# The last dilated key tile is projected directly behind the other three, ahead of the first gate chunk

**Profiler page.** The page is one execution under the profiler, slowest core; times in us unless marked ns, Lnnn a source line. Parts: engine busy times, 40 slices in busy tenths (PEclk is TensorE's granted clock), DMA queues, the critical chain, the costliest instruction groups (busy, mean ns, idle before and its releaser), DMA issues.

```text
span 468.4 us, 5415 instructions; the slowest of 8 cores (456.3 to 468.4 us)
## 1 busy us (share of the span) xinstructions
PE 433.3 (93%) x2112; PEld 354.6 (76%) x2112; DVE 305.6 (65%) x335; ACT 261.8 (56%) x300; POOL 0.2 (0%) x4
## 2 busy tenths in 40 slices
PE   1999999999999999999999799998895999997994
PEld 0888788778777878897887577787674888877883
DVE  2992335477734544896834966988646599888692
ACT  4952484435553555553635559758455687667661
POOL 0000000000000000000000000000000000000000
PEclk9999999999999999999999799999998999998998
DMA  7960147241100032134317469698938799999931
GB/s 201 314 198 0 43 137 225 85 141 52 45 1 0 1 114 74 46 106 146 127 45 228 141 203 317 181 352 275 327 86 323 243 326 326 344 339 339 350 156 45
DMA packets 18488, 82.01 MB, mean 175 GB/s; under 512 B 2432, under 2 KB 2688, under 8 KB 14112
## 3 DMA queue, kind: packets, MB, share of 16 engines
q1 hardware_dynamic: 18464, 81.68, 53.4%
HBM read 80.68 MB, written 0.52 MB: 173 GB/s over the span
## 4 chain that ended last, share of the span: by engine, by line
PE 68%; DMA 11%; DVE 11%; ACT 5%; issue 3%; DVEq 0%; SPq 0%; ACTq 0%
PE ps L615 19%; PE ps L597 12%; PE ps L865 9%; PE ps L731 7%; DMA w_raw<-weights_in 7%; PE ps L908 7%; PE ps L646 5%; DMA w2a_raw<-weights_in 4%; PE ps L679 4%; DVE w_lo L1198 3%; PE ps L664 2%; ACT w_hi L951 2%; PE ps L687 2%; DVE e L1294 1%; DVE wx_lo L1198 1%
## 5 line engine op out<-in xcount | busy, mean ns | idle before, releaser
L1198 DVE TENSOR_TENSOR w_lo<-w_raw,w_hi 128x1024 fp32r<-128x1024 f32 x61 | 72.8, 1222 | 47.4 <-ACT w_hi L951 47.0
L951 ACT ACTIVATE w_hi<-w_raw 128x1024 fp32r<-128x1024 f32 x61 | 62.1, 1050 | 15.4 <-DMA w_raw<-weights_in 15.4
L1203 DVE TENSOR_TENSOR w2a<-w2a_raw,w2a 128x2048 fp32r<-128x2048 f32 x16 | 36.5, 2289 | 11.5 <-ACT w2a L956 11.5
L615 PE MATMUL ps<-w_hi,n_hi 128*128 128x512 f32 x112 | 36.7, 408 | 0.0
L615 PE MATMUL ps<-w_hi,n_lo 128*128 128x512 f32 x112 | 34.9, 392 | 0.0
L615 PE MATMUL ps<-w_lo,n_hi 128*128 128x512 f32 x112 | 34.8, 391 | 0.0
L956 ACT ACTIVATE w2a<-w2a_raw 128x2048 fp32r<-128x2048 f32 x16 | 30.4, 1916 | 7.5 <-DMA w2a_raw<-weights_in 7.5
L597 PE MATMUL ps<-n_hi,w_hi 128*128 128x512 f32 (+1 forms) x128 | 29.5, 372 | 0.0
L597 PE MATMUL ps<-n_hi,w_lo 128*128 128x512 f32 (+1 forms) x128 | 28.2, 362 | 0.0
L597 PE MATMUL ps<-n_lo,w_hi 128*128 128x512 f32 (+1 forms) x128 | 28.2, 362 | 0.0
L1291 DVE SCALAR_TENSOR_TENSOR e<-z,e 128x1024 f32<-128x1024 f32 x8 | 9.8, 1226 | 24.2 <-ACT e L1040 24.2
(11 more groups left out here) (228 smaller groups left out, 856.9 us busy)
## 6 DMA issues: line engine op xcount, KB each, us to landing
w_raw<-weights_in SPq DMA_DIRECT2D x61, 512.0 KB, 6.1
w2a_raw<-weights_in SPq DMA_DIRECT2D x16, 1024.0 KB, 15.0
w2c_raw<-weights_in SPq DMA_DIRECT2D x9, 1024.0 KB, 16.8
w2b_raw<-weights_in SPq DMA_DIRECT2D x8, 1024.0 KB, 16.5
wx_raw<-weights_in SPq DMA_DIRECT2D x11, 512.0 KB, 8.9
x_f<-x_t_in SPq DMA_DIRECT2D x8, 512.0 KB, 12.6
gain_r<-gain_rows_in SPq DMA_DIRECT2D x3, 512.0 KB, 9.1
mem_f<-mem_t_in SPq DMA_DIRECT2D x1, 1024.0 KB, 6.2
```

Source lines behind the costliest of these rows:

```text
L615: ins = pe.matmul(to, a(j * per_unit + m), w[:, blk(m, HALF)], start=(j == 0 and n == 0 and m == 0), stop=(u == units[-1] and n == 2 and m ...
L951: act.activation(hi, raw, ACT.Copy).then_inc(w_rounded, 1)
L1198: dve.tensor_tensor(lo, raw, hi.bitcast(F32), ALU.subtract).then_inc(w_rest, 1)
L1203: dve.tensor_tensor(lo, raw, hi.bitcast(F32), ALU.subtract).then_inc(w2_rest, 1)
```

**Old kernel.**

- median of 3 runs: 472.99 us (470.85, 472.99, 478.8)
- the profiled execution: 470.21 us
- its span on core 6, the slowest: 468.4 us
- spans of the other cores: 456.3 to 467.9 us
- TensorE busy: 433.3 us (93%)
- VectorE busy: 305.6 us (65%)
- ScalarE busy: 261.8 us (56%)
- bytes moved by DMA: 82.01 MB, mean 175 GB/s

**Reference program.**

```python
proj = n @ w_in            # n = RMSNorm(h)
qa, ka, va, qb, kb, vb, gate_a, gate_b = split(proj)
qa, ka = rope(qa), rope(ka)                  # first quarter of each head
o_a = dilated_attention(qa, ka, va)          # 8 heads, three strides
o_b = stick_breaking(qb, kb, vb)             # 8 heads
y = (sigmoid(gate_a) * (o_a @ w_up_a) + sigmoid(gate_b) * (o_b @ w_up_b)) @ w_out
h = h + y
h = h + memory_attention(h, mem)             # 4 heads, 256 rows
h = h + swiglu(h)
```

**Patch.** Key tile 3 is appended to the list of groups directly behind tiles 0 to 2, ahead of gate chunk 0.

```diff
-G_KA = [add_key_tile("ka") for _ in range(3)]
+G_KA = [add_key_tile("ka") for _ in range(4)]
 G_GATE = [add_group("gate", 4)]
-G_KA.append(add_key_tile("ka"))
 G_MMEAN = add_group("mmean", 0)
```

**Estimate beforehand.** TensorE, 93% busy, bounds it through idle time or halved clock. A 2.8 us gain less 2.6 us of half clock gives -0.2 us, 470.0; plus 1.3 for run spread, 471.3 us. Range 466.5 to 477.

**Outcome.** The edit saved 0.57% of the run time.

The changed kernel takes 0.9943 of the time of the kernel before, 95% interval 0.9921 to 0.9966: 0.57% less, 2.7 us of the profiled execution's 470.21. But the forecast's own case, -0.2 us or a ratio of 0.9996, lies outside the interval. The profiled execution took 464.83 us, 5.4 less than the one before; it is the quickest of the 23.

The account below looks back on a forecast made before the run.

Parts of the forecast that it names:

- the forecast's own case: New wait of 2.0 us at logits 10 halves the clock as the old one did; gain 0.2 us, chance 0.38.
- TensorE up to logits 10: With the key half moved in front, TensorE is free for logits 10 at 220.12, against 221.76 before.
- the walk: The prediction's step-by-step timing of the changed order from measured rows, up to logits 15.
- The new wait at logits 10: TensorE waits 2.0 us for head 9's maxima, behind key tile 1's exchange and two subtractions instead of one.
- its upper bound: Key tile 1's exchange lands at 214.61, behind load 27; the other bound was 212.7, 7.3 us after its issue.
- The wait at logits 11: Second wait of TensorE, 0.77 us, for maxima 11; absorbed if the clock is halved behind logits 10.
- Gate chunk 1: Its first matmul comes at 246.86, 2.57 us later than before.
- Logits 14: They start at 262.39 after a 0.45 us wait, only 0.24 us earlier than before, if the clock stays full.
- The halved clock: From about 223, behind the wait at logits 10, half clock costs 3.4 us, 2.6 after logits 11; chance 0.38.
- full-clock rival: Waits of 2.0 and 0.77 us come at logits 10 and 11 without halving the clock; gain 2.8 us, chance 0.25.
- The starved unit: Load 36 lands later, TensorE waits 2.6 us at logits 14, clock halved again; 4.5 us slower, 474.7; chance 0.18.
- The gain behind logits 15: Loads behind logits 15 are released by TensorE's progress and move with it, so the gain carries on unchanged.

Follow-up runs that it names:

- e1: Kernel before with its order of groups, only key tile 3's exchange and rotation one place earlier (exchange in place 35, rotation in 36); ratio 0.9926 in its second run.
- e2: Changed kernel with key tile 3's exchange and rotation back in their old places; no ratio, logits 7 to 15 as long as before or up to 2 us longer.
- e4: Changed kernel with key tile 1's exchange issued ahead of the memory rows' 1 MB load and load 27; ratio 0.9900 in its second run.

**Why the prediction was right, and where it was not.**

*What bounds it.* Right. The one wait for the rotation and the halved clock behind it were the price, and taking the rotation away from there (e1) gives the gain without moving the key tile, putting it back (e2) loses it.

*TensorE up to logits 10.* Right: free at 220.31 on core 1 (221.00 less 0.69), starting 0.1 later at logits 9 than in the walk, which had 220.12.

*The new wait at logits 10.* The place, the cause (the exchange, then two subtractions) and the sign were right; **its size, 2.0 us, was the step that failed** for the profiled execution. The walk held the landing of the exchange at 214.61, its upper bound, on the ground that it stays behind load 27. Two things were wrong in that. The landing of load 27 itself is no constant: issued 13.1 us after the start of logits 7 on every core, it took 5.7 to 9.4 us over the sixteen core profiles of the changed kernel, and with it the exchange landed 19.7 to 23.2 us after that start, where the walk's 214.61 is 22.8. And the exchange can pass it: it came 0.7 to 0.9 us behind load 27 on ten of the sixteen, as the walk had it, and 0.12 behind it on one, but up to 0.37 ahead of it on five. Core 1 of the first profile is one of these: load 27 took 8.77 us, as long as before, and landed at 213.86, the exchange at 213.49, between the two bounds. Beyond VectorE's slack each microsecond of the landing is one of the wait, and the wait was 0.69 to 1.00 us on three cores of the first profile, none on the other five, and 0.11 to 2.43 in the second. The ring order of the Trainium skill (DMA: Bandwidth & Descriptors, section Queues, rings and completion order) was drawn on too widely there: it holds for each DMA engine, and the same section has completion as "not FIFO per issuing engine". The five core profiles in which the exchange landed first agree with that sentence. That its transfers of eight rows were through on their engines while another still worked on the load would explain them, but no run shows it.

*The wait at logits 11.* Right: 0.77 predicted, 0.67 to 0.70 measured wherever logits 10 waited and the clock stayed full; none where the clock was halved, also as predicted.

*Gate chunk 1.* Expected at 246.86, 2.57 later than before; it began at 245.70, 1.16 sooner than expected, nearly the 1.3 us by which the wait at logits 10 was smaller.

*Logits 14.* Expected to wait 0.45 us; none on any core of either profile. Load 36 was given 6.75 us and took 5.10 on core 1, 1.65 less. With the smaller waits in front, logits 14 began at 260.71, not 262.39.

*The halved clock.* The forecast gave it 0.38 and the full clock 0.25. Neither is the whole: behind logits 10 one core of eight ran so in the first profile and three in the second. The measured gain, 2.7 us, lies at that of the full-clock rival, 2.8, but by luck: against the halved cores of before, the stretch alone gives 4 to 8 us to cores with a full clock and 0 to 5 to the others. That the range holds the time owes as much to its width, from a gain of 3.7 us to a loss of 6.8 on the execution before. The forecast took one outcome for all cores and executions where there is a spread of landings, and compared its 2.0 with two waits of before, 1.88 and 2.04, as if a length decided; a wait of 1.00 was enough on core 2, and one of 2.13 at logits 14 on core 6 of e2 was not.

*The starved unit.* Did not come: no load of units 29 to 36 kept TensorE waiting in either profile.

*The gain behind logits 15.* That it moves on unchanged was said in one sentence and was too simple: with the larger gains of e1 and e4 the part behind logits 15 took longer, in part around 310 us.

**What to carry to other kernels.**

When a wait ends with an engine's last small step (here a rotation that stands behind other work in order), look for a place where that step can run earlier by itself, before moving the large work that feeds it: the two lines of e1 give at least as much as the change in the stretch. When a walk by the rows has a DMA's landing in it, carry its spread through to the end, not one value, since a chain with little slack turns it into waits one for one; and issue a small exchange that a chain waits for ahead of large loads, not behind them.

**What the runs showed of the hardware that was not expected.**

A short wait of TensorE can be followed by a halved clock, and a longer one need not be: 1.00 us on core 2 of the changed kernel was followed by 6.8 us at 0.50, a wait of 1.88 on core 1 before was not the earlier trace rows, and one of 0.40 on core 0 of the kernel with the rotation put back was, for 3.4 us from 224.8. Four microseconds in front were followed by 10.2 us at half clock on every core.

In the kernel before the even cores were the slow ones, 465.6 to 468.4 us against 456.3 to 459.7; in the changed kernel's first profile cores 1, 2, 5 and 7 were, 462.6 to 463.1 against 452.5 to 454.4. Of each pair (0 and 1, 2 and 3, and so on) one was slow in both, but not always the same one, so a core is to be compared with the slow or the quick ones of the other profile, not with its own number.
